# A streaming-encoder layer on 8 cores: biases, constants and states packed into fewer loads, and every weight chunk cast straight into its ring slot

### What is the reference?

```python
z = rms_norm(x, norm_g) @ w_in + b_in
mq, mk, mv, mo, mz, mi, mf, aq, ak, av, az, gm, ga = split(z)
# mLSTM branch
q, k = split(silu(causal_conv(concat(mq, mk), conv_buf, conv_w, conv_b)))
h, C, n, m = scan(mlstm_chunk, (C0, n0, m0), blocks of 64 of (q, k * 128**-0.5, mv, mi, mf))
h_m = sigmoid(mo) * rms_norm(h, m_head_g)
# attention branch: own chunk of 64 and the 8 chunks before it
p = softmax(rms_norm(aq) @ rms_norm(ak).T * 64**-0.5 + rel_bias[clip(dist, -128, 128) + 128])
h_a = p @ av
# merge
u_m = (h_m * silu(mz)) @ w_bm
u_a = (h_a * silu(az)) @ w_ba
y = x + (sigmoid(gm) * u_m + sigmoid(ga) * u_a) @ w_out
# returned besides y: C, n, m, the last 3 pre-conv rows, the newest k and v
```

### What was edited?

1. **Weights.** `NDIRECT` goes from 12 to 68: no chunk is cast DRAM to DRAM any more. Every chunk's first load is a casting DMA of GpSimd into its ring slot, once the slot's last user has ended and the slot's own store, if it had one, has landed; SyncE's queue waits for its arrival and stores it to `wscr`. Later loads come from `wscr` as before. `w_all` and `wscr` are laid out with each chunk contiguous.
2. **Constants.** Nine small loads of ScalarE's queue become two (`cpack`, `ident`). The sample streams' `m` state and convolution rows come in `cpack`, so eight small transposes on PE and four loads of SyncE's queue go; DVE copies them.
3. **States.** C and n are loaded and stored as one 128 x 516 block for each stream, where before C went as rows of 512 B and n as a column of 4 B elements.
4. **Position biases.** They are loaded by ScalarE's queue into the tile `thg` (not used yet at that time) rather than by SyncE's queue into `stage`, and are made into exponentials later in the order.

```diff
-NCAST, NDIRECT = 12, 12
+NCAST, NDIRECT = 12, 68
...
-        light += [(0.3 + 5.5 * n, ("el", n)), (5 + 5.5 * n, ("eb", n))]
+        light += [(0.3 + 2 * n, ("el", n)), (11.2 + 2.4 * n, ("eb", n))]
...
-    w_all = din("w_all", [17, 128, 4096]); w_g = din("w_g", [128, 288])
+    w_all = din("w_all", [68, 128, 1024]); w_g = din("w_g", [128, 288])
...
+        relt = thg[:].bitcast(F32)
...
-            for dst, src in [(ident_f, ident_d), (gx, gx_d), (bfm, b_fm), (cw, cw_d), (cb, cb_d), (bg, b_g), (mg, mg_d), (gqk, gqk_d),
-                             (relc, relb_c)]:
-                act.dma_start(out=dst[:], in_=src).then_inc(*tick("l_gx" if dst is gx else "l_const", dst.name, 16))
+            for dst, src in [(cpack, cpack_d), (ident_f, ident_d)]:
+                act.dma_start(out=dst[:], in_=src).then_inc(*tick("l_const", dst.name, 16))
...
+                if kind == "el":
+                    k = s[1]
+                    if k < 2:
+                        act.dma_start(out=relt[:, k * 1024:(k + 1) * 1024], in_=relb_t[:, k * 1024:(k + 1) * 1024]).then_inc(*tick(f"l_eb{k}", 0, 16))
...
+                        if t == 0:
+                            W.wait_ge(*at("d_eb", 1))
...
-                        pool.dma_start(out=chunk(q), in_=w_all[g, :, c * 1024:(c + 1) * 1024]).then_inc(*tick(*arrival(q), 16))
+                        pool.dma_start(out=chunk(q), in_=w_all[4 * g + c]).then_inc(*tick(*arrival(q), 16))
...
-                    sp.dma_start(out=wscr[g, :, c * 1024:(c + 1) * 1024], in_=chunk(q)).then_inc(*tick(f"s_w{PLACE[q]}", q, 16))
-                if kind == "el":
-                    k = s[1]
-                    for e in turn("st0", s) + turn("st1", s):
-                        W.wait_ge(*e)
-                    if k < 2:
-                        sp.dma_start(out=stage[:, :], in_=relb_t[:, k * 1024:(k + 1) * 1024]).then_inc(*tick(f"l_eb{k}", 0, 16))
+                    sp.dma_start(out=wscr[4 * g + c], in_=chunk(q)).then_inc(*tick(f"s_w{PLACE[q]}", q, 16))
+                if kind in ("el", "eb", "wc"):
...
-                    turn("st0", s); turn("st1", s)
-                    for g in range(2):
-                        sp.dma_start(out=stage[3 * g:3 * g + 3, :], in_=st_conv[g]).then_inc(*tick("l_sconv", g, 16))
                     for g in range(2):
                         W.wait_ge(*at("d_xs", (0, 3)))
-                        sp.dma_start(out=Cfs[g][:, :, 0:128], in_=st_C[g].rearrange("h k v -> k h v")).then_inc(*tick("l_sC", (g, "C"), 16))
-                        with nc.allow_non_contiguous_dma("one column"):
-                            sp.dma_start(out=Cfs[g][:, :, 128:129], in_=st_n[g].rearrange("h (k o) -> k h o", o=1)) \
-                                .then_inc(*tick("l_sC", (g, "n"), 16))
-                    for g in range(2):
-                        sp.dma_start(out=Gexs[:, 24 * g:24 * g + 1], in_=st_m[g].rearrange("(h o) -> h o", o=1)).then_inc(*tick("l_sm", g, 16))
+                        sp.dma_start(out=ybuf[:, g * 516:(g + 1) * 516], in_=st_Cn[g]).then_inc(*tick("l_sC", g, 16))
```

More of the change, by code:

```diff
@@ L419, in build_pass @@
     x_p = din("x_p", [2, SEQ, D]); x_s = din("x_s", [2, TS, D])
-    st_C = din("st_C", [2, 4, 128, 128]); st_n = din("st_n", [2, 4, 128]); st_m = din("st_m", [2, 4])
-    st_conv = din("st_conv", [2, 3, D]); ck = din("ck", [2, 512, 512]); cv = din("cv", [2, 512, 512])
-    w_all = din("w_all", [17, 128, 4096]); w_g = din("w_g", [128, 288])
[L423 to L426, removed]
+    st_Cn = din("st_Cn", [2, 128, 516]); ck = din("ck", [2, 512, 512]); cv = din("cv", [2, 512, 512])
+    w_all = din("w_all", [68, 128, 1024]); w_g = din("w_g", [128, 288])
+    cpack_d = din("cpack", [128, 160]); b_tm = din("b_tm", [2, 512]); sel2_d = din("sel2", [2, 256])
+    relb_t = din("relb_t", [128, 8 * 2 * 128])
     relb_s3 = din("relb_s3", [128, 8 * 16]); relb_sn = din("relb_sn", [16, 8 * 16])
@@ L429, in build_pass @@
     vmask_d = din("vmask", [128, 3 * 128])
-    wscr = nc.dram_tensor("wscr", [17, 128, 4096], BF16, kind="Internal").ap()
+    wscr = nc.dram_tensor("wscr", [68, 128, 1024], BF16, kind="Internal").ap()
     y_p = dout("y_p", [2, SEQ, D]); y_s = dout("y_s", [2, TS, D])
-    C_p = dout("C_p", [2, 4, 128, 128]); n_p = dout("n_p", [2, 4, 128]); m_p = dout("m_p", [2, 4])
+    Cn_p = dout("Cn_p", [2, 128, 516]); m_p = dout("m_p", [2, 4])
     conv_p = dout("conv_p", [2, 3, D]); k_p = dout("k_p", [2, 512, 512]); v_p = dout("v_p", [2, 512, 512])
-    C_s = dout("C_s", [2, 4, 128, 128]); n_s = dout("n_s", [2, 4, 128]); m_s = dout("m_s", [2, 4])
+    Cn_s = dout("Cn_s", [2, 128, 516]); m_s = dout("m_s", [2, 4])
     conv_s = dout("conv_s", [2, 3, D]); k_s = dout("k_s", [2, TS, 512]); v_s = dout("v_s", [2, TS, 512])
@@ L469, in build_pass @@
         EBSn = sb("EBSn", [16, 8 * 16], BF16)
-        relc = sb("relc", [128, 8], F32)
         ring = sb("ring", [128, NCHUNK * 1024], BF16)
@@ L545, in bc @@
             return ap.unsqueeze(axis).to_broadcast(list(shape))
+        bfm, cw, cb, mg = cpack[:, 0:44], cpack[:, 44:76], cpack[:, 76:84], cpack[:, 84:88]
+        gqk, relc, gx = cpack[:, 88:90], cpack[:, 90:98], cpack[:, 98:106]
+        bg, stm = cpack[0:4, 106:108], cpack[0:4, 108:110]
+        convin = cpack[:, 110:158].rearrange("p (c g r) -> p c g r", c=8, g=2)
+        relt = thg[:].bitcast(F32)
         zsv = mixT[:, 0:304].rearrange("p (c g r) -> p c g r", c=8, g=2)
@@ L663, in tensor_program @@
                 t, NT, sm, p, key = T.no, T.NT, small(T.no), par(T.no), s[1:]
-                if kind == "x0":
-                    W.wait_ge(*C.total("l_const")); W.wait_ge(*C.total("l_sconv"))
-                    for e in turn("XA", s):
-                        W.wait_ge(*e)
[L668 to L672, removed]
+                if kind == "xb":
                     n = T.subs[s[2]]["n"]
@@ L908, in scalar_program @@
             W = Waits(act)
-            for dst, src in [(ident_f, ident_d), (gx, gx_d), (bfm, b_fm), (cw, cw_d), (cb, cb_d), (bg, b_g), (mg, mg_d), (gqk, gqk_d),
-                             (relc, relb_c)]:
-                act.dma_start(out=dst[:], in_=src).then_inc(*tick("l_gx" if dst is gx else "l_const", dst.name, 16))
+            for dst, src in [(cpack, cpack_d), (ident_f, ident_d)]:
+                act.dma_start(out=dst[:], in_=src).then_inc(*tick("l_const", dst.name, 16))
             for C.pos, s in enumerate(ORDER):
                 kind = s[0]
-                if kind in ("wl", "el", "wc", "yl"):
+                if kind in ("wl", "wc", "yl"):
+                    continue
+                if kind == "el":
+                    k = s[1]
+                    if k < 2:
+                        act.dma_start(out=relt[:, k * 1024:(k + 1) * 1024], in_=relb_t[:, k * 1024:(k + 1) * 1024]).then_inc(*tick(f"l_eb{k}", 0, 16))
+                    else:
+                        for e in turn("st0", s) + turn("st1", s):
+                            W.wait_ge(*e)
+                        act.dma_start(out=stage[:, 0:128], in_=relb_s3).then_inc(*tick("l_eb2", 0, 16))
+                        act.dma_start(out=stage[0:16, 128:256], in_=relb_sn).then_inc(*tick("l_eb2", 1, 16))
                     continue
@@ L921, in scalar_program @@
                             h = k * 4 + h4
-                            i = act.activation(out=stage[:, h4 * 256:(h4 + 1) * 256], in_=stage[:, h4 * 256:(h4 + 1) * 256],
+                            i = act.activation(out=relt[:, h * 256:(h + 1) * 256], in_=relt[:, h * 256:(h + 1) * 256],
                                                func=AF.Exp, bias=relc[:, h:h + 1], scale=1.0)
@@ L1143, in vector_program @@
                         W.wait_ge(*at("a_eb", k)); W.wait_ge(*C.total("c_small"))
-                        dve.tensor_tensor(out=EBMv[:, 4 * k:4 * k + 4, :, :], in0=stage[:].rearrange("p (h j q) -> p h j q", h=4, j=2),
-                                          in1=bc(vm[:, 1:3, :], [128, 4, 2, 128], 1), op=ALU.mult) \
-                            .then_inc(*tick("d_eb", k, ends=[("st0", ("el", k)), ("st1", ("el", k))]))
+                        dve.tensor_tensor(out=EBMv[:, 4 * k:4 * k + 4, :, :],
+                                          in0=relt[:, k * 1024:(k + 1) * 1024].rearrange("p (h j q) -> p h j q", h=4, j=2),
+                                          in1=bc(vm[:, 1:3, :], [128, 4, 2, 128], 1), op=ALU.mult).then_inc(*tick("d_eb", k))
                     continue
@@ L1150, in vector_program @@
                 if kind == "x0":
-                    W.wait_ge(*at("p_sconv", 0)); W.wait_ge(*at("o_set", "all"))
-                    dve.tensor_copy(out=zsv[:, :, :, 0:3], in_=pXA[:, 0:48].rearrange("p (c g r) -> p c g r", g=2, c=8)) \
-                        .then_inc(*tick("d_sz", 0, ends=[("XA", s)]))
+                    W.wait_ge(*C.total("l_const")); W.wait_ge(*at("o_set", "all"))
+                    dve.tensor_copy(out=zsv[:, :, :, 0:3], in_=convin).then_inc(*tick("d_sz", 0))
```

(54 more changed lines are left out.)

16 lines of the change are left out of this document (2 added, 14 removed).

### What does the profiler show before the change?

The page is one execution under the profiler, slowest core; times in us unless marked ns, Lnnn a source line. Parts: engine busy times, 40 slices in busy tenths (PEclk is TensorE's granted clock), DMA queues, the critical chain, the costliest instruction groups (busy, mean ns, idle before and its releaser), DMA issues.

```text
span 1617.0 us, 29984 instructions; the slowest of 8 cores (1595.6 to 1617.0 us)
## 1 busy us (share of the span) xinstructions
PE 1326.8 (82%) x8792; PEld 681.9 (42%) x8954; DVE 856.9 (53%) x1580; ACT 807.4 (50%) x1640; POOL 324.6 (20%) x519
## 2 busy tenths in 40 slices
PE   4135776588888899889997988799988999798997
PEld 2012333344444345444554444444544455344552
DVE  4026435355355754666457646665467545765433
ACT  3054454345454555655555645456555656465430
POOL 5110222112231112211221112211221121112212
PEclk9666888789999999999999999999999999999999
DMA  9977599437845556464845475555555564648685
GB/s 165 122 118 164 91 117 123 66 66 138 181 114 145 129 125 170 129 159 99 214 126 155 120 137 163 158 137 118 167 152 132 125 176 112 170 106 205 121 204 90
DMA packets 132305, 222.74 MB, mean 138 GB/s; under 512 B 26146, under 2 KB 30774, under 8 KB 132148
## 3 DMA queue, kind: packets, MB, share of 16 engines
q1 hardware_dynamic: 111036, 200.49, 50.6%
q0 software_dynamic: 19952, 20.20, 11.9%
q10 hardware_dynamic: 1160, 0.12, 0.1%
HBM read 215.47 MB, written 40.17 MB: 158 GB/s over the span
## 4 chain that ended last, share of the span: by engine, by line
PE 56%; issue 11%; DVE 10%; ACT 10%; DMA 8%; SPq 2%; POOL 2%; ACTq 1%; DVEq 1%; POOLq 0%; another core or an unknown queue 0%
PE ps_pA L696 28%; PE ps_pA L708 5%; PE ps_pA L888 5%; DMA wscr<-sb_ring 4%; DVE sb_CA L1267 4%; PE ps_pA L901 4%; PE ps_pS L812 3%; ACT sb_CA L993 2%; ACT sb_PT L1116 2%; DMA sb_xin<-x_p 1%; PE ps_pXA L828 1%; DMA sb_ring<-wscr 1%; ACT sb_TH L1041 1%; PE ps_pA L709 1%; DVE sb_aqT L1336 1%
## 5 line engine op out<-in xcount | busy, mean ns | idle before, releaser
L696 PE MATMUL ps_pA<-sb_hT,sb_ring 128*128 128x512 bf16 x2712 | 690.5, 398 | 29.1 <-issue 5.2
L696 PEld LDWEIGHTS ps_pA<-sb_hT,sb_ring 128*128 128x128 bf16 x2816 | 268.8, 102 | 325.4 <-issue 85.8
L1116 ACT ACTIVATE sb_PT<-ps_pS 128x512 bf16<-128x512 f32 x280 | 167.3, 598 | 92.4 <-PE ps_pS L812 91.9
L1267 DVE SCALAR_TENSOR_TENSOR sb_CA<-sb_zr,sb_cw,sb_CA 128x512 f32<-128x512 bf16 x192 | 146.0, 760 | 19.1 <-ACT sb_mixT L979 4.5
L1030 ACT ACTIVATE sb_thg<-ps_pA,sb_bfm_h 128x512 bf16<-128x512 f32 x120 | 82.5, 689 | 127.7 <-PE ps_pA L696 124.9
L812 PE MATMUL ps_pS<-sb_aqT,sb_KTr 128*128 128x128 bf16 x1120 | 110.4, 222 | 34.2 <-ACT sb_PT L1116 32.7
L1606 POOL TENSOR_TENSOR sb_mixT<-sb_scr 128x512 bf16<-128x512 f32 x64 | 86.2, 1346 | 254.9 <-DVE sb_scr L1464 224.0
L812 PEld LDWEIGHTS ps_pS<-sb_aqT,sb_KTr 128*128 128x128 bf16 x1120 | 81.9, 99 | 104.2 <-issue 61.2
L901 PE MATMUL ps_pA<-sb_ring,sb_mixT 128*128 128x512 bf16 x485 | 121.6, 392 | 4.5 <-POOL sb_mixT L1606 2.3
L708 PE MATMUL ps_pA<-sb_ring,sb_hT 128*128 128x512 bf16 x495 | 123.1, 388 | 1.2 <-DVE sb_QR L1284 0.4
L1464 DVE SCALAR_TENSOR_TENSOR sb_scr<-sb_thg,ps_pA 128x512 f32<-128x512 bf16 x120 | 81.5, 686 | 71.2 <-PE ps_pA L888 62.3
(11 more groups left out here) (265 smaller groups left out, 1946.8 us busy)
## 6 DMA issues: line engine op xcount, KB each, us to landing
sb_ring<-wscr SPq DMA_DIRECT2D x532, 256.0 KB, 5.0
sb_xin<-x_p SPq DMA_DIRECT2D x30, 512.0 KB, 5.7
wscr<-w_all POOLq DMA_DIRECT2D x56, 256.0 KB, 8.8
sb_ybuf<-x_p SPq DMA_DIRECT2D x56, 256.0 KB, 4.1
y_p<-sb_ybuf SPq DMA_DIRECT2D x56, 256.0 KB, 2.8
sb_ring<-w_all POOLq DMA_DIRECT2D x12, 256.0 KB, 15.6
wscr<-sb_ring SPq DMA_DIRECT2D x12, 256.0 KB, 6.1
v_p<-sb_stage SPq DMA_DIRECT2D x8, 256.0 KB, 2.6
```

The lines of the kernel that those rows point to most:

```text
L696: i = pe.matmul(pA[b][:, 0:NT], lhsT=wv[:, kc, :], rhs=hTv[p][:, kc, 0:NT], start=(kc == 0), stop=(kc == 7))
L1116: act.activation(out=PT[:, nb * 512:(nb + 1) * 512], in_=pS[:, :], func=AF.Exp, scale=0.125) \
L1267: dve.scalar_tensor_tensor(out=acc, in0=zr[z][:, jt:jt + 512], scalar=cw[:, ch * 4 + jt:ch * 4 + jt + 1], in1=acc, op0=ALU.mult, op1=ALU.a ...
```

### How long did it take before?

| | |
|---|---|
| median of 3 runs | 1620.81 us |
| profiled execution: span of the slowest core | 1617.0 us |
| its other cores | 1595.6 to 1614.7 us |
| PE busy | 1326.8 us (82%) |
| DVE, ACT, POOL busy | 856.9, 807.4, 324.6 us |
| chain that ended last: PE | 56% |
| chain that ended last: DMA | 8%, half of it `wscr<-sb_ring` |
| casting DMA (q0) | 20.20 MB written, 11.9% of 16 engines' span |
| other DMA (q1) | 200.49 MB, 50.6% |

### Did it help?

Change in run time: -2.9%.

The changed kernel took 1575.56 us (median of 4, 1573.71 to 1604.86) against 1619.96 us before (median of 4, the three runs above and one more): ratio 0.971, 95% interval 0.9674 to 0.9746, 44 us less by the medians. Where a gain is given in us beside a ratio, it is that share of 1620 us. Profiled spans are one execution each, on different chips, and stand beside the ratios as a second witness only; a start of a stage is that of the slowest core.

The account below looks back on a forecast made before the run. PE waiting for weights behind SyncE's queue was taken to bound the first 330 us, PE the later tiles. 16.8 + 31 + about 10, less 8, gave about 50 us gained: 1570 us, range 1525 to 1612.

Parts of the forecast that it names:

- What bounds the kernel, and where the change acts: First 330 us: PE waits for weights through SyncE's queue and one DMA kind; later tiles, bound by PE, do not change.
- 16.8 us from the small state loads: SyncE's queue, 24.5 to 41.4 us: two state loads (n columns, m) hold it; removal gains 16.8 us, nearly certain.
- Stores return to 6.1 us, worth 31 us: Stores of ring chunks to scratch, no longer behind casts, return towards 6.1 us; about 31 of 49 us gained.
- The price of the refill, 5 to 10 us: Tile 0 and tile 1: slower refill of ring slots, some rounds late behind GpSimd's in-order waits; 5 to 10 us lost.
- About 10 us from biases and the clock: In the first 330 us: about 10 us gained from smaller waits on the biases and the clock restored.
- The way to the other side: Casts into the ring land in 40 us, PE waits every round: 85 us over 68 chunks, about 1656 us; slower 0.09.

### Why was the prediction right, and where it was not?

The forecast was 1570 us (1525 to 1612), faster with 0.83; 1575.56 us was measured. The total was right, in part by luck; of its terms, several were not.

**What bounds the kernel, and where the change acts.** Said: only the first 330 us, where PE waits for weights behind SyncE's queue. It held: of 44.9 us between the profiled executions, 49.0 were gained by the first attention matmul, and 12 of them given back in tile 1 and partly won again.

**16.8 us from the small state loads, "nearly certain".** This step failed. With the new state, constant and bias loads alone the kernel gained 12.5 us by ratio (0.9923, 0.99 to 0.9946), but nothing at the first attention matmul (255.2 us against 249.8), and next to the weight part they gave next to nothing: 1592.3 us profiled with both on the old layout, 1594.3 with the weight part alone. The queue came free 19 us earlier, and the first store landed after 14.2 us rather than 31.5. But the reload behind it then waited until 47.6 us for a cast DRAM to DRAM, whose chunk it was to load, the next two stores still took 18.9 and 14.7 us, and the sixth reload went out at 125.9 us instead of 113.7. It depends on the rest of the kernel, though: on top of the contiguous layout, and without the weight part, the same loads took the first attention matmul from 246.8 to 233.3 us. Time that a queue is held counts only if what comes behind can be served sooner.

**Stores return to 6.1 us, worth 31 us.** The size was right and the mechanism wrong. (The three stores that were summed, 49 us, are also only half of the six in the chain from 41 to 114 us, which took 69.4 us.) With the weight part alone the kernel gained 29 us (0.9822, 0.9754 to 0.9889). But its stores got slower: in the changed kernel their median in the first 130 us is 14.8 us, not 6.1. The main cause of the gain is that in the first 130 us nothing on SyncE's queue waits any more for a store or a cast DRAM to DRAM to land; before, it stood 73.7 us for stores there. Before, each reload of a slot waited there for the store issued just ahead of it (31.5 us at 41.46), and the next stores and the bias load stood behind; ScalarE waited 36.7 us for the biases and PE 37.1 us for ScalarE. That these waits cost time is shown: with the 12 stores issued together ahead of the reloads, the bias loads on another queue, and every cast DRAM to DRAM left in place, the kernel took 0.983 of the time before (0.98 to 0.9859), and the queue's waits for stores fell to 8.2 us. In total that is as much as the weight part gives (0.9822), but not at the same place: the first attention matmul came 21.7 us sooner, with the weight part alone 40.7 us. The other 19 us came only with the weight part, which takes the casts away: with them in place the queue now stood 31.9 us for casts to land. Whether these waits or the casts' work in the DMA engines cost the 19 us, no run separates. That kernel lost only 5.6 us of its lead up to the first output projection, the weight part alone 27, and so the totals meet. It took both edits: the stores together alone gave 0.9966, the bias loads moved alone 0.998, since PE had two waits side by side, for chunks and for ScalarE. The Trainium skill, "DMA: Bandwidth & Descriptors", section "Anatomy of one DMA — SWDGE (gpsimd) path", says that a DMA's wait is held by the sequencer that issues it and not by the DMA engines; the trace agrees, as every later load of that queue stood for 31.5 us.

**The layout.** The prediction did not speak of it; this is its missed term. A chunk in one contiguous block rather than in rows 16 KB or 8 KB apart was worth 21 us alone (0.9872, 0.9801 to 0.9943) and 15 to 20 us within the change (0.980 without it against 0.971; 1592.3 us profiled without it, 1572.1 with it). For the same 256 KB in rows of 2 KB a reload landed, with the layout changed alone, in 3.4 us rather than 5.0, and q1 took 43.9% of the engines' span rather than 50.6%; within the change it was 3.0 us rather than 4.1, and 40.6% rather than 45.8%. The rest of the fall of q1 goes with the state, constant and bias loads, which alone left it at 45.4%, with reloads in 4.3 us. In the later tiles that is idle time of a queue that nobody waits for: from the convolution rows of tile 3 to the end, the changed kernel took 891.0 us and the one with the weight part alone 891.3. It counts where landing times are in the chain: within the change 6.2 us up to the first attention matmul (207.0 us without it, 200.8 with it), and 19.6 up to the first output projection (462.0 and 442.4). The same page of the Trainium skill, section "Latency and other measured facts", lists rates of a copy that fall as the distance between rows grows from 512 KB to 4 MB, and names tiles laid out contiguously as one way out; here it paid at 8 and 16 KB too, with landing in 3.4 us rather than 5.0.

**The price of the refill, 5 to 10 us.** Size near, mechanism half right: 12 us between the first attention matmul and the first output projection. GpSimd did stand in its own order, 17.13 us for one store in tile 1, as forecast. But that store came at the end of a chain on SyncE's queue, where stores and reloads again went turn by turn: the queue stood 27.9 us for eight stores from 360 to 425 us. This is the wait that the change had removed from the first 130 us, and the prediction did not foresee it here. With the weight part alone the price was 27 us (40.7 us of lead down to 13.3).

**About 10 us from biases and the clock.** The bias part alone gave 0.998, and taken out of the change it cost nothing (0.9657, with an interval that holds 0.971). The granted clock did rise, from 0.70 to 0.77 between 20 and 130 us and from 0.928 to 0.933 over the slowest core's span; what that is worth by itself no run separates.

So the sum came out by compensation, which is luck: 12.5 us at most, alone, instead of 16.8 for the states, 29 for the weights, 21 for a layout that was not counted, none for the biases. Weight part and layout alone multiply to 0.9822 x 0.9872 = 0.970, near the measured 0.971. By the two intervals that product is uncertain by some 0.01, an estimate, which is 16 us, so it does not show that the states add nothing beside them. The way to the other side, casts that land in 40 us, did not occur: they landed in 10.5 us in the first 330 us.

Open: whether the 12.5 us of states, constants and biases alone are real (the profiled cores do not show them) and what would give them; what these parts add beside weight part and layout, as no run had just those two; whether the casts cost by the waits for them or by their work in the DMA engines; and why rows 8 KB apart cost more than contiguous ones.

### What carries over to other kernels?

An issuing queue that runs in order turns a wait for landing into a wait for all that is listed behind it, so issue independent stores and loads first, or put the waits on an engine with nothing urgent behind. Look for the same order later in the kernel too: here it came back in tile 1, where 12 us of the lead were lost, and 27 with the weight part alone. Where two waits stand side by side, removing either alone shows nothing (0.998 and 0.9966 here, 0.983 together), so a null result of one edit does not clear its suspect. Lay out a chunk that is moved as a whole as one block, and look for the gain only where landing times are in the chain.

### What did the runs show of the hardware?

- The same 256 KB, 128 rows of 2 KB, from HBM: a median of 4.1 to 5.3 us to landing in the seven kernels where the rows lie 8 KB apart, 3.0 to 3.4 us in the four where they are contiguous, with the same number of packets on q1 (111036) before and with the layout alone. There q0, with the casts DRAM to DRAM, went from 19952 packets to 13680.
- Stores of 256 KB issued into full DMA engines land late: after 14.2 us when issued at 22.5 us (DMA share 1.06 until then), after 31.5 us when issued at 41.5 (share 1.20), and in a median of 26.2 us when twelve were issued together (1.10); the median of the kernel before is 6.1.
- More outstanding transfers went with more throughput: with the 12 stores outstanding at once and the biases on another queue 159 GB/s from 20 to 130 us, against 125 with the biases moved alone, though a store took 26.2 us. The mix moved as well: 17 reloads from the scratch were issued there, against 6.
